# Two transformer blocks on one core: an earlier sine, dummy roots ahead of squares, split norm rows, and a reordered first attention

### What is the reference?

```python
def rms_norm(x, g):
    return x * lax.rsqrt(jnp.mean(x * x, axis=-1, keepdims=True) + EPS) * g

# first block
h = h + 0.5 * rms_norm(swiglu(rms_norm(h, g0), w_gu, w_down), g1)            # norms 0, 1
z = rms_norm(h, g2) @ w_in + b_in                                            # norm 2
mix = concat([sink_swa_gqa(...), dilated_mixture(...)])                      # first attention, 16 heads of 64
h = h + rms_norm(mix @ w_out + b_out, g3)                                    # norm 3
h = h + 0.5 * rms_norm(swiglu(rms_norm(h, g4), ...), g5)                     # norms 4, 5
h = h + rms_norm(sigmoid(rms_norm(h, g6) @ w_gate) * (p @ w_proj), g7)       # norms 6, 7

# second block, two layers
h = modulate(rms_norm(x, g), shift1, scale1)     # norms 8, 10: tokens and context
...                                              # attention and a long convolution
f = jnp.sin(freq[0] * (z @ fw1 + fb1))           # the convolution's filter: three sines in a row
f = jnp.sin(freq[1] * (f @ fw2 + fb2))
f = jnp.sin(freq[2] * (f @ fw3 + fb3))
g_attn, g_hyena = jnp.split(sigmoid(gate_logits), 2)
x = x + gate1 * ((g_attn * (attn @ w_o_attn) + g_hyena * (hyo @ w_o_hyena)) @ w_out)
x = x + gate2 * swiglu(modulate(rms_norm(x, g), shift2, scale2))   # norms 9 (with context), 11
return rms_norm(x, g)                                              # norm 12
```

### What does the change do?

1. The first of the filter's three sines of the second layer is moved from behind the merge's second sigmoid to a place ahead of the wait for it.
2. A dummy root on one column (`root_table`) is put ahead of squares in the norms 1, 5, 3, 7, 9, 10, 11 and 12. In the norms 1 and 5 it stands between the squares 0 to 5 and the squares 6 and 7.
3. The norms over 512 tokens (8, 9, 10) hold each half's statistics apart, take the reciprocal and spread the row in two halves, and ScalarE copies the context's row after the second modulated tile.
4. In the first attention the value copies go from VectorE to ScalarE, the products with the values alternate between two banks, the maxima of a group stand ahead of the previous group's normalisation, and TensorE's order is new: scores are taken up to two groups in advance.

```diff
+CTX_DONE = {8: 1, 9: 2, 10: 3}
+MIX_BANK = (6, 0, 6, 0)
...
+        def grouped_half(n_norm, v):
+            a = TX if n_norm in COPIED else 64 * v
+            return RT[:, a:a + 64]
...
-                if n_norm in CTX_BANK:
-                    act.wait_ge(S("n_bc"), ROWS_DONE[n_norm])
-                    act.activation(RT[:, TX:TB], PS[:, CTX_BANK[n_norm], 0:TX], ACT.Copy).then_inc(S("n_rtc"), 1)
+            def root_table():
+                act.wait_ge(S("const"), 3)
+                act.activation(UNUSED[:, :], EPSC[:, 0:1], ACT.Sqrt)
+            def context_row(n_norm):
+                act.wait_ge(S("n_bcc"), CTX_DONE[n_norm])
+                act.activation(RT[:, TX:TB], PS[:, CTX_BANK[n_norm], 0:TX], ACT.Copy).then_inc(S("n_rtc"), 1)
...
-                squares(lambda k: acc(k, TX), lambda k: SQ1[:, k, :], lambda k: acc_ready(act, f + "_dn", inst, k, TX))
+                for ks in (range(6), range(6, KT)):
+                    if ks[0]:
+                        root_table()
+                    squares(lambda k: acc(k, TX), lambda k: SQ1[:, k, :], lambda k: acc_ready(act, f + "_dn", inst, k, TX), ks)
...
                 def keys_out(g):
                     act.wait_ge(S("a_tr"), g + 1)
+                    if g >= 2:
+                        act.wait_ge(S("a_pv"), g - 1)
...
+                for b in range(3):
+                    act.wait_ge(S("vt_tr"), b + 1)
+                    n = 4 if b < 2 else 2
+                    act.activation(VT1[:, 4 * b:4 * b + n, :], PS[:, 3 + b, 0:n * P].rearrange("p (a n) -> p a n", n=P), ACT.Copy)\
+                       .then_inc(S("vt_ev"), 1)
...
+                    if g >= 1:
+                        keys_out(g - 1)
                     if g >= 2:
                         mixed_hi(g - 2)
-                    if g >= 1:
-                        keys_out(g - 1)
+                keys_out(3)
                 mixed_hi(2)
-                keys_out(3)
                 mixed_hi(3)
                 act.wait_ge(S("mod_used"), 31)
+                root_table()
...
+            root_table()
             embedded_squares(3)
...
+                    if t == 4 and k == 1:
+                        context_row(n_norm)
...
                 else:
+                    root_table()
                     modulated(10, 2, 0, 0, 4, lambda k: act.wait_ge(S("xd"), 2 * (k + 1)))
...
                         split_w(i, c + g + AHEAD)
+                        if layer == 0 and m == 0 and g == 1:
+                            filter_sine(1, 0)
                         act.wait_ge(S("pe_done"), lin(i, 3, c + g + 1))
...
                     if layer == 0 and m == 0:
-                        for l in range(3):
+                        for l in range(1, 3):
                             filter_sine(1, l)
...
+                root_table()
                 squares(lambda k: X[:, k, 0:nt], lambda k: SQ2[:, k, 0:nt], updated, range(4))
...
+            root_table()
             squares(lambda k: X[:, k, 0:TX], lambda k: SQ1[:, k, :], lambda k: act.wait_ge(S("xd"), 2 * KT + k + 1))
...
-                    dve.reciprocal(grouped(n_norm, t), grouped(n_norm, t)).then_inc(S("n_rt"), 1)
+                    dve.reciprocal(grouped_half(n_norm, 0), grouped_half(n_norm, 0)).then_inc(S("n_rt"), 1)
+                    if t == 4:
+                        dve.reciprocal(grouped_half(n_norm, 1), grouped_half(n_norm, 1)).then_inc(S("n_rt2"), 1)
...
                     dve.wait_ge(S("a_s"), g + 1)
+                    if g >= 2:
+                        dve.wait_ge(S("a_tr"), g - 1)
...
-                for b in range(3):
-                    dve.wait_ge(S("vt_tr"), b + 1)
-                    n = 4 if b < 2 else 2
-                    dve.tensor_copy(VT1[:, 4 * b:4 * b + n, :], PS[:, 3 + b, 0:n * P].rearrange("p (a n) -> p a n", n=P))\
-                       .then_inc(S("vt_ev"), 1)
                 for g in range(4):
                     if g < 3:
                         scores_in(g + 1)
+                        score_maxima(g + 1)
                     normalise(g)
-                    if g < 3:
-                        score_maxima(g + 1)
                     if g >= 2:
                         mixed_lo(g - 2)
...
-                    w = 32 * t
+                    v = t // 2
                     for g in range(4):
-                        last = pe.matmul(PS[32 * g:32 * g + 32, STAT_BANK[n_norm], 0:w], ONES[:, 0:32], src[:, k, g * w:g * w + w],
-                                         start=k == 0, stop=k == KT - 1)
+                        tokens = src[:, k, 0:P * t].rearrange("p (v g n) -> p g v n", v=v, g=4)[:, g, :, :]
+                        out = PS[32 * g:32 * g + 32, STAT_BANK[n_norm], 0:64 * v].rearrange("p (v n) -> p v n", v=v)
+                        last = pe.matmul(out, ONES[:, 0:32], tokens, start=k == 0, stop=k == KT - 1)
...
-                pe.wait_ge(S("n_rt"), n_norm + 1)
-                for g in range(4):
-                    bank, col = (ROW_BANK[n_norm], g * w) if g * w < TX else (CTX_BANK[n_norm], g * w - TX)
-                    last = pe.matmul(PS[:, bank, col:col + w], IDENT[:, 32 * g:32 * g + 1].broadcast_to([P, P]),
-                                     grouped(n_norm, t), start=True, stop=True)
-                last.then_inc(S("n_bc"), 1)
+                for v in range(n_stat(n_norm) // 2):
+                    if v == 0:
+                        pe.wait_ge(S("n_rt"), n_norm + 1)
+                    else:
+                        pe.wait_ge(S("n_rt2"), CTX_DONE[n_norm])
+                    bank = CTX_BANK[n_norm] if v else ROW_BANK[n_norm]
+                    for g in range(4):
+                        last = pe.matmul(PS[:, bank, 64 * g:64 * g + 64], IDENT[:, 32 * g:32 * g + 1].broadcast_to([P, P]),
+                                         grouped_half(n_norm, v), start=True, stop=True)
+                    last.then_inc(S("n_bcc" if v else "n_bc"), 1)
...
                     pe.wait_ge(S("a_pt"), g + 1)
-                    if g:
-                        pe.wait_ge(S("act_lo"), 2 * KT + 2 * g)
+                    if g == 1:
+                        pe.wait_ge(S("a_sb"), 12)
+                    elif g >= 2:
+                        pe.wait_ge(S("act_lo"), 2 * KT + 2 * g - 2)
...
-                for g in range(4):
-                    if g < 3:
-                        scores(g + 1)
-                    if g:
-                        if g >= 2:
-                            modulation(*((26, 27, 28), (29,))[g - 2])
-                        mixed(g - 1)
-                    if g < 2:
-                        modulation(*((20, 21, 22, 23), (24, 25))[g])
-                    keys_first(g)
+                scores(1)
+                modulation(20, 21, 22)
+                scores(2)
+                keys_first(0)
+                modulation(23, 24)
+                scores(3)
+                keys_first(1)
+                mixed(0)
+                modulation(25, 26, 27)
+                keys_first(2)
+                mixed(1)
+                modulation(28, 29)
+                keys_first(3)
+                mixed(2)
                 modulation(30)
                 mixed(3)
```

More of the change, by code:

```diff
@@ L321, in two_blocks_kernel @@
         EPSC = sm("EPSC", [P, 2])
+        UNUSED = sm("UNUSED", [P, 1])
         PS = ctx.enter_context(nc.psum_tensor("PS", [P, 8, 512], F32))
@@ L758, in mixed_hi @@
                     act.wait_ge(S("a_pv"), g + 1)
-                    act.activation(AHI1[:, 2 * g:2 * g + 2, :], PS[:, 6, :].rearrange("p (t n) -> p t n", t=2), ACT.Copy)\
+                    act.activation(AHI1[:, 2 * g:2 * g + 2, :], PS[:, MIX_BANK[g], :].rearrange("p (t n) -> p t n", t=2), ACT.Copy)\
                        .then_inc(S("act_hi"), 2)
+                for b in range(3):
[3 more added lines that the diff above has]
+                       .then_inc(S("vt_ev"), 1)
                 for g in range(4):
@@ L1261, in mixed_lo @@
                     dve.wait_ge(S("act_hi"), 2 * KT + 2 * g + 2)
-                    dve.tensor_tensor(ALO1[:, 2 * g:2 * g + 2, :], PS[:, 6, :].rearrange("p (t n) -> p t n", t=2),
+                    dve.tensor_tensor(ALO1[:, 2 * g:2 * g + 2, :], PS[:, MIX_BANK[g], :].rearrange("p (t n) -> p t n", t=2),
                                       AHI1[:, 2 * g:2 * g + 2, :].bitcast(F32), ALU.subtract).then_inc(S("act_lo"), 2)
@@ L1748, in norm_rows @@
             def norm_rows(n_norm):
-                t = n_stat(n_norm)
-                w = 32 * t
-                pe.wait_ge(S("n_rt"), n_norm + 1)
-                for g in range(4):
-                    bank, col = (ROW_BANK[n_norm], g * w) if g * w < TX else (CTX_BANK[n_norm], g * w - TX)
-                    last = pe.matmul(PS[:, bank, col:col + w], IDENT[:, 32 * g:32 * g + 1].broadcast_to([P, P]),
-                                     grouped(n_norm, t), start=True, stop=True)
-                last.then_inc(S("n_bc"), 1)
+                for v in range(n_stat(n_norm) // 2):
```

(3 more changed lines are left out.)

### Where does the old version spend its time?

One profiled execution on the slowest core, in us unless ns is written; L12 is line 12 of the kernel. 1 busy time (PEld: TensorE's weight loads), 2 busy tenths in 40 slices (PEclk: granted clock), 3 DMA queues, 4 the chain that ended last, 5 costly groups with the idle time before them and its releaser, 6 DMA issues.

```text
span 1971.8 us, 29332 instructions
## 1 busy us (share of the span) xinstructions
PE 1889.2 (96%) x12364; PEld 1640.0 (83%) x12364; DVE 961.2 (49%) x1143; ACT 756.1 (38%) x919; POOL 119.4 (6%) x116
## 2 busy tenths in 40 slices
PE   7999998999999999999999999999998989999998
PEld 6989895888997788767787778888887968989997
DVE  5545465554565526764334422223335585564454
ACT  5334434433435533254323521213225435353342
POOL 3000111200003201000000100000001010000000
PEclk8999999999999899999999999999998999999998
DMA  8996476699543322002233243332315312556651
GB/s 250 324 308 242 149 256 237 214 288 294 194 162 107 123 86 86 22 0 83 85 107 107 64 113 97 94 106 86 107 64 171 129 65 65 191 139 183 190 181 54
DMA packets 289297, 287.09 MB, mean 146 GB/s; under 512 B 8700, under 2 KB 265363, under 8 KB 283052
## 3 DMA queue, kind: packets, MB, share of 16 engines
q1 hardware_dynamic: 286856, 279.88, 44.9%
q0 software_dynamic: 2112, 5.68, 0.9%
q10 hardware_dynamic: 227, 0.06, 0.0%
HBM read 283.07 MB, written 2.38 MB: 145 GB/s over the span
## 4 chain that ended last, share of the span: by engine, by line
PE 86%; DVE 5%; ACT 4%; POOL 3%; issue 1%; DMA 0%; POOLq 0%; SPq 0%; DVEq 0%; ACTq 0%
PE PS L1614 26%; PE PS L1615 25%; PE PS L1616 25%; PE PS L1730 2%; PE PS L2171 1%; POOL SQ L571 1%; POOL X L587 1%; PE PS L2159 1%; PE PS L2133 1%; DVE WLO L1019 1%; ACT PB L920 1%; PE PS L1995 1%; PE PS L1756 1%; PE PS L2193 1%; ACT SB L766 1%
## 5 line engine op out<-in xcount | busy, mean ns | idle before, releaser
L1614 PE MATMUL PS<-AHI,WHI 128*128 128x256 f32 (+1 forms) x2480 | 795.9, 321 | 12.7 <-DVE ALO L1108 6.1
L1615 PE MATMUL PS<-ALO,WHI 128*128 128x256 f32 (+1 forms) x2480 | 785.1, 317 | 0.0
L1616 PE MATMUL PS<-AHI,WLO 128*128 128x256 f32 (+1 forms) x2480 | 784.8, 316 | 0.0
L1019 DVE TENSOR_TENSOR WLO<-RAW,WHI 128x2048 fp32r<-128x2048 f32 x210 | 484.9, 2310 | 429.2 <-ACT WHI L639 429.1
L1614 PEld LDWEIGHTS PS<-AHI,WHI 128*128 128x128 f32 x2480 | 477.3, 192 | 73.8 <-issue 22.0
L639 ACT ACTIVATE WHI<-RAW 128x2048 fp32r<-128x2048 f32 x210 | 400.5, 1908 | 270.5 <-PE PS L1616 249.4
L1615 PEld LDWEIGHTS PS<-ALO,WHI 128*128 128x128 f32 x2480 | 477.7, 193 | 29.1 <-issue 1.0
L1616 PEld LDWEIGHTS PS<-AHI,WLO 128*128 128x128 f32 x2480 | 477.2, 192 | 28.9
L1614 PE MATMUL PS<-SHI,WHI 128*128 128x256 f32 (+1 forms) x704 | 220.5, 313 | 0.0
L1615 PE MATMUL PS<-SLO,WHI 128*128 128x256 f32 (+1 forms) x704 | 218.7, 311 | 0.0
L1616 PE MATMUL PS<-SHI,WLO 128*128 128x256 f32 (+1 forms) x704 | 218.7, 311 | 0.0
(11 more groups left out here) (263 smaller groups left out, 1650.3 us busy)
## 6 DMA issues: line engine op xcount, KB each, us to landing
RAW<-in_w_in_dram SPq DMA_DIRECT2D x98, 512.0 KB, 4.5
MRAW<-in_w_mod_dram SPq DMA_DIRECT2D x48, 1024.0 KB, 6.2
RAW<-in_ffn_w_gu_dram SPq DMA_DIRECT2D x88, 512.0 KB, 7.4
RAW<-in_w_gate_up_dram SPq DMA_DIRECT2D x88, 512.0 KB, 4.9
RAW<-in_ffn_w_down_dram SPq DMA_DIRECT2D x44, 512.0 KB, 4.3
RAW<-in_w_down_dram SPq DMA_DIRECT2D x44, 512.0 KB, 3.9
RAW<-in_w_out_dram SPq DMA_DIRECT2D x24, 512.0 KB, 4.4
RAW<-in_w_o_attn_dram SPq DMA_DIRECT2D x16, 512.0 KB, 3.9
```

The lines of the kernel that those rows point to most:

```text
L1019: dve.tensor_tensor(WLO[:, c % RING, :], RAW[:, c % RING, :], WHI[:, c % RING, :].bitcast(F32), ALU.subtract)\
L1614: pe.matmul(out, whi, xhi, start=first, stop=False, skip_group_check=shared)
L1615: pe.matmul(out, whi, xlo, start=False, stop=False, skip_group_check=shared)
L1616: return pe.matmul(out, wlo, xhi, start=False, stop=last, skip_group_check=shared)
```

### How long did it take before?

| | |
|---|---|
| median of three runs | 1974.36 us (1973.0 to 1974.42) |
| the profiled execution: its own time, its span | 1973.66 us, 1971.8 us |
| TensorE matmuls busy | 1889.2 us, 96% |
| VectorE, ScalarE, GpSimd busy | 961.2 us (49%), 756.1 us (38%), 119.4 us (6%) |
| mean granted TensorE clock | 0.982 of full speed |
| HBM read | 283.07 MB, 145 GB/s over the span |

### Faster or slower?

The kernel now needs 1.0% less time.

The changed kernel takes 1954.68 us (median of 4 runs, 1952.29 to 1958.1) against 1974.39 us before (4 runs, 1973.0 to 1976.9): a ratio of 0.990 with a 95% interval of 0.9879 to 0.9921, so 19.7 us less. The forecast was 1956.4 us, range 1948 to 1965.

A forecast was written before the change was run, and what follows sets the result against it. TensorE was taken to bound the kernel; norms 8.0, sine 6.5 and attention 5.0 us sum to 19.5 us, with 1.5 us given back elsewhere, giving 1956.4 us, range 1948 to 1965 us.

The forecast's parts named there:

- the named parts: The gains forecast at the norms, the sine and the attention: 8.0 + 6.5 + 5.0 = 19.5 us.
- given back elsewhere: At no named place in the kernel: 1.5 us expected to be lost again, subtracted from the 19.5 us.
- The sine, forecast 6.5 us: Filter's sine moved ahead of the second sigmoid: TensorE's 4.64 us wait goes, plus about 2 us of low clock behind it.
- The early root fetch, forecast 5.0 us: Root's table fetch hidden in ScalarE's idle time: 0.8 us each at norms 3, 9, 10, 11, 12; 0.5 at 1, 5.
- the clock's part: Stretch behind the sine's gap ran at granted clock 0.59, said to cost about 2 us more.
- The split norm rows, forecast 3.0 us: Norms 8, 9 and 10: shorter reciprocal on the path and half the spreading matmuls, 1.0 us each.
- halves the spreading matmuls: Norms 8, 9, 10: splitting halves the matmuls that spread the row, 2.08 us at the low clock; within 1.0 us each.
- The attention, forecast 5 us: First attention, 9 of 50 us TensorE gaps: alternating banks, value copies off VectorE and work queued in advance save 5 us.
- the alternating banks: First attention: alternation removes waits such as 3.05 us before a value product for the previous one's low half.
- give 1 to 2 us back per group: First attention: normalisation standing behind the next maxima loses 1 to 2 us per group, counted within the 5 us.

### Why was the prediction right, and which of its terms were off?

**The main cause.** TensorE is busy 96% of the time, and what the change took away are mostly waits of TensorE. In the traces TensorE waits 14.6 us less at the places touched: 5.8 us for the reciprocals of norms, 4.6 us for the filter's sine, 4.2 us in the first attention. All its idle time fell by 17.4 us, and its busy time by 4.0 us, at a granted clock of 0.986 for 0.982. The span fell by 21.4 us and the timed median by 19.7 us. The forecast was 1956.4 us: 19.5 us for the named parts, less 1.5 us that was expected to be given back elsewhere. The measured time was 1954.68 us.

**The sine, forecast 6.5 us: right.** The wait of 4.64 us stood before the filter's second product, because the sine was queued behind a sigmoid that needs a whole chunk. With the sine alone put back the wait was again 4.64 us, the clock behind it was 0.54 and 0.78 in two stretches of 5 us, the merge with its norm took 6.9 us longer and the kernel 8.3 us.

**The early root fetch, forecast 5.0 us: right in the waits.** Without the dummy roots TensorE's wait for the reciprocals was 8.6 us against 3.6 us: 5.0 us. The timed cost was 8.2 us, 1962.93 against 1954.68 us, with executions 7.4 and 5.8 us apart. The forecast had added the clock's part to the sine and not here, but the traces don't show that this was the miss. The spreading matmuls of the last norm took 1.10 us with the dummy root and 1.97 us without; at norm 11 they took 1.60 us with it and 1.10 us without; and at norm 10, where 16 of them took 3.68 us with it and 2.00 us without, the clock ate up the whole gain. How much of the 3 us beyond the waits is the edit's and how much is chance, the runs do not separate. The fetch itself is 1.28 us in every trace; the Trainium skill's page "ScalarE: Activation LUTs", section "What ACT_TABLE_LOAD costs", has about 1283 ns, and the traces agree.

**The split norm rows, forecast 3.0 us: the step that failed.** It was said that the split shortens the reciprocal and "halves the spreading matmuls", 1.0 us at each of three norms. The first is so, 0.95 to 0.55 us. The second isn't: at full clock eight matmuls of 64 columns hold VectorE up for 1.14 us where eight of 128 columns took 1.20 us. The trace before already held both sizes, 128 columns at norm 9 and 64 at norm 11:

```profile
1110.54 1.16 PE L1756 MATMUL PS<-RT,IDENT 128*128 128x128 f32 x8 [1.25 <-DVE RT L1096]
1760.46 1.10 PE L1756 MATMUL PS<-RT,IDENT 128*128 128x64 f32 x8 [1.97 <-DVE RT L1096]
```

At a granted clock of 0.50 the same pair is 2.08 us (norm 10) and 1.97 us (norm 12), in the same trace. Each of these matmuls has a weight load of its own, 192 ns in the median, as the changed kernel's trace has it for these instructions (min/median/max):

```profile
L1790 PEld LDWEIGHTS PS<-RT,IDENT x96: 184/192/334, 235.6 to 1940.8; 128*128 128x128 f32 x96
```

The Trainium skill's page "TensorE: Matmul & The Clock Gate", section "Back-to-back issue gap", says that in a stream of pairs of weight load and matmul the spacing is set by both. The trace agrees: 1.10 us for eight at 64 columns, 1.16 us at 128.

The split also doubles the number of these matmuls in TensorE's queue. At the full granted clock that is 2.00 us for 1.16 us (norm 9), at the low one 3.68 us for 2.08 us (norm 10). At norm 8 the clock decides more than the split: 16 took 1.90 us in the changed kernel, at a granted clock of 1.00, and 3.52 us in the kernel with the sine put back, whose code is the same there, at 0.50 (8 took 1.92 us before, at 0.50):

```profile
645.58 1.90 PE L1790 MATMUL PS<-RT,IDENT 128*128 128x64 f32 x16
```

```profile
647.79 3.52 PE L1788 MATMUL PS<-RT,IDENT 128*128 128x64 f32 x16
```

From the last sums to the first product behind the norm, the split cost 0.15 us at norm 9 and saved 1.01 us at norm 10. There 0.40 us was the reciprocal and 0.50 us a faster first low half on VectorE, which the forecast didn't name. So one of the three norms gave the 1.0 us forecast, and for another reason in part. With the rows taken whole again the kernel took 1956.6 us, 1.9 us more, with an interval that overlaps the changed kernel's nearly whole.

**The attention, forecast 5 us: somewhat less, for a reason that was half wrong.** With the old attention the kernel took 3.6 us more, the stretch itself 2.7 to 4.1 us. The forecast credited the alternating banks with removing the waits of 3.05 and 1.15 us for the low half. With all products in one bank only 0.6 us of them came back: it is the rest of the reordering, with transposes and modulation matmuls between a product and the next, that covers them. That the maxima ahead of the normalisation give 1 to 2 us back per group isn't shown either: turned around, the waits only moved (4.4 for 4.5 us), and the 2.8 us by which that kernel was faster in the median can't be told from the spread. The value copies on ScalarE were not undone alone, so their share stays open.

**The 1.5 us "given back elsewhere"** had no row behind it, and no run shows it. The parts undone one at a time add up to 8.3 + 8.2 + 3.6 + 1.9 = 22.0 us against 19.7 us measured; with 1 to 8 us between the executions of one kernel that is agreement. That the total came within 1.7 us of the forecast is in part luck: the split and the attention gave less than forecast and the other two parts more in time.

### What carries over to other kernels?

Price a wait of TensorE with the stretch of halved clock that follows it in the trace: here 4.6 us cost 6.9 us in its stage. The short waits at seven norms, 5.0 us together, could not be priced so; what the clock did behind them differed from norm to norm. A table fetch that stands behind the last operand costs its 1.28 us less what the sum's tail covers, 0.77 us at norm 10; the dummy root ahead of it took ScalarE 0.20 us, and the waits for squares were 8.4 us with it and 8.2 us without. Don't count a small matmul by its columns where each has its own weight load: halving the columns saved 0.06 us in 1.20, and doubled the count. Look for the smaller size in the trace you have before you forecast it.

### What did the runs show of the hardware that was not expected?

The granted clock falls at different places in different executions, even in code that is the same. In the stretch from 10 to 20 us it was 0.70 in the changed kernel and 1.00 in the kernel with the sine put back, whose code is the same there. And here are norms 7 and 8, from about the last matmul of the gate to the first of the next projection, the same two kernels in the same order:

```profile
627.05:649.22 22.17, 17.27 (x158) 8.57 (x157) 12.16 (x21) 12.90 (x22) 8.41 (x10) 0.85 0.22 72
```

```profile
629.33:654.48 25.15, 19.73 (x157) 10.49 (x156) 14.40 (x27) 14.15 (x25) 10.26 (x12) 0.80 0.35 114
```

One stretch, one code, 22.17 and 25.15 us, at clocks of 0.85 and 0.80. Differences of one to three microseconds between single traces of this kernel are of that size, so a part of that worth is judged by its waits, and by the way from one instruction to the next at the same clock, and not by the span.
